# Clamping the forget gates at their eviction, and taking the differences inside fours for two heads behind the scans

**Profiler page.** One profiled execution on the slowest core, in us unless ns is written; L12 is line 12 of the kernel. 1 busy time (PEld: TensorE's weight loads), 2 busy tenths in 40 slices (PEclk: granted clock), 3 DMA queues, 4 the chain that ended last, 5 costly groups with the idle time before them and its releaser, 6 DMA issues.

```text
span 1632.8 us, 25994 instructions
## 1 busy us (share of the span) xinstructions
PE 1547.6 (95%) x10450; PEld 1483.6 (91%) x10450; DVE 927.1 (57%) x1727; ACT 653.4 (40%) x1190; POOL 900.8 (55%) x391
## 2 busy tenths in 40 slices
PE   7899999999999889999898999999999997999997
PEld 7899989998999789999888999889899996999996
DVE  4874774256866854422447748643477668544224
ACT  5434443344434343433344344343444433433233
POOL 6555453444455557666754554444445455566764
PEclk9999999999999989999999999999999999999999
DMA  8333443333545334444433335433345353354442
GB/s 278 116 116 117 164 167 118 121 128 118 171 144 161 112 93 153 149 150 149 135 105 115 117 104 198 145 114 122 118 149 167 106 166 94 116 152 147 154 144 83
DMA packets 66256, 223.60 MB, mean 137 GB/s; under 512 B 8024, under 2 KB 12632, under 8 KB 66136
## 3 DMA queue, kind: packets, MB, share of 16 engines
q1 hardware_dynamic: 66136, 221.93, 42.4%
HBM read 206.33 MB, written 15.58 MB: 136 GB/s over the span
## 4 chain that ended last, share of the span: by engine, by line
PE 84%; DVE 11%; ACT 2%; issue 2%; DMA 1%; SPq 0%; DVEq 0%; ACTq 0%
PE gps L1207 24%; PE gps L1208 23%; PE gps L1209 23%; PE xp L1433 2%; PE xp L1370 1%; PE xp L1435 1%; DVE mix L940 1%; PE xp L1348 1%; DVE rs L1099 1%; DMA raw<-in_w 1%; PE xp L1422 1%; DVE mix L828 1%; PE xp L1329 1%; PE xp L1339 1%; DVE mix L1134 1%
## 5 line engine op out<-in xcount | busy, mean ns | idle before, releaser
L570 POOL TENSOR_TENSOR wlo<-raw,whi 128x1024 fp32r<-128x1024 f32 x362 | 879.7, 2432 | 703.8 <-ACT whi L591 432.6
L1207 PE MATMUL gps<-xh,whi 128*128 128x320 f32 x2000 | 644.4, 322 | 43.3 <-DVE xl L1144 22.7
L1208 PE MATMUL gps<-xl,whi 128*128 128x320 f32 x2000 | 626.7, 313 | 0.0
L1209 PE MATMUL gps<-xh,wlo 128*128 128x320 f32 x2000 | 626.4, 313 | 0.0
L591 ACT ACTIVATE whi<-raw 128x1024 fp32r<-128x1024 f32 x258 | 273.0, 1058 | 501.7 <-PE gps L1209 447.6
L1207 PEld LDWEIGHTS gps<-xh,whi 128*128 128x128 f32 x2000 | 384.1, 192 | 51.7 <-issue 29.6
L1208 PEld LDWEIGHTS gps<-xl,whi 128*128 128x128 f32 x2000 | 384.2, 192 | 3.2 <-issue 0.4
L1209 PEld LDWEIGHTS gps<-xh,wlo 128*128 128x128 f32 x2000 | 383.3, 192 | 0.0
L1207 PE MATMUL gps<-ah,whi 128*128 128x320 f32 x640 | 200.5, 313 | 0.6
L1208 PE MATMUL gps<-al,whi 128*128 128x320 f32 x640 | 198.7, 310 | 0.0
L1209 PE MATMUL gps<-ah,wlo 128*128 128x320 f32 x640 | 198.7, 310 | 0.0
(11 more groups left out here) (279 smaller groups left out, 1827.3 us busy)
## 6 DMA issues: line engine op xcount, KB each, us to landing
raw<-in_w SPq DMA_DIRECT2D x362, 512.0 KB, 3.6
s<-in_st SPq DMA_DIRECT2D x24, 512.0 KB, 4.5
out_ss<-s SPq DMA_DIRECT2D x24, 512.0 KB, 2.7
con<-in_cst SPq DMA_DIRECT2D x4, 526.0 KB, 6.1
out_sp<-pst SPq DMA_DIRECT2D x24, 64.0 KB, 2.6
mix<-in_x SPq DMA_DIRECT2D x4, 320.0 KB, 5.6
out_y<-mix SPq DMA_DIRECT2D x8, 160.0 KB, 1.9
ee<-in_cst SPq DMA_DIRECT2D x1, 224.0 KB, 4.8
```

The source lines that it names most:

```text
L570: nc.gpsimd.tensor_tensor(wlo[:, c % RING, :, :], raw[:, c % RING, :, :], whi[:, c % RING, :, :].bitcast(F32), ALU.subtract).then_inc(lo_d ...
L1207: M(out, hi, xhi, start=start, stop=False)
L1208: M(out, hi, xlo, start=False, stop=False)
L1209: return M(out, lo, xhi, start=False, stop=stop)
```

**Timings so far.**

| what | before |
|---|---|
| median of three runs | 1632.7 us (1632.21 to 1633.67) |
| profiled execution, its own time | 1634.62 us |
| profiled execution, span | 1632.8 us |
| mean granted TensorE clock | 0.975 |
| TensorE (PE) busy | 1547.6 us, 95% |
| weight loads (PEld) busy | 1483.6 us, 91% |
| VectorE (DVE) busy | 927.1 us, 57% |
| ScalarE (ACT) busy | 653.4 us, 40% |
| GpSimd (POOL) busy | 900.8 us, 55% |
| chain that ended last | PE 84%, DVE 11%, ACT 2%, issue 2%, DMA 1% |

**Computes.**

```python
fc = heads(f_c, H_C)
kc = (1.0 - lbh) * jax.nn.sigmoid(-fc)
log_f = jnp.log1p(-jnp.minimum(kc, GATE_CLAMP))
hC, Sh1 = _gla_chunked(jax.nn.silu(heads(q_c, H_C)), kc, heads(i_c, H_C), log_f, Sh0)
# inside _gla_chunked, for each chunk:
Bc = jnp.cumsum(gc, axis=1)
diff = jnp.where(causal, Bc[:, :, None] - Bc[:, None, :], 0.0)
A = jnp.einsum('bthk,bshk,btshk->bhts', qc, kc, jnp.where(causal, jnp.exp(diff), 0.0))
```

**Modification.** The exponential of a forget-gate tile goes to its PSUM bank instead of the SBUF tile. VectorE reads it there twice: once for the key (as before, from SBUF) and once more with the clamp, into the place where the logarithm is taken. The clamp at the head of c_log is gone. The subtraction at the head of each c_first is gone too; each c_log does it for its two heads in one instruction behind the two scans.

```diff
@@ -165,8 +165,8 @@
 
 BEFORE = "before"
 PHASES = {
-    "c_log": (("dve", BEFORE), ("act", 0), ("dve", 1)),
-    "c_first": (("dve", BEFORE), ("act", 0), ("dve", 1)),
+    "c_log": (("act", BEFORE), ("dve", 0)),
+    "c_first": (("act", BEFORE), ("dve", 0)),
 
     "c_level": (("pe", BEFORE), ("dve", 0), ("act", 1), ("dve", 0), ("dve", 2)),
     "c_last": (("pe", BEFORE), ("dve", 0), ("act", 1), ("dve", 0), ("dve", 2)),
@@ -645,8 +645,10 @@
                 act.wait_ge(dve_part, seconds[0])
                 if a == "oA":
                     nc.scalar.activation(za[:, 2, b, :], t, ACT.Exp).then_inc(tile_free["act"], 1)
+                elif a == "fC":
+                    nc.scalar.activation(gps[g % BANKS][:, 0:T], t, ACT.Exp, scale=-1.0).then_inc(act_part, 1)
                 else:
-                    nc.scalar.activation(t, t, ACT.Exp, scale=-1.0 if a == "fC" else 1.0).then_inc(act_part, 1)
+                    nc.scalar.activation(t, t, ACT.Exp).then_inc(act_part, 1)
 
             def phase(stage, n, h, k, layer, done):
 
@@ -809,7 +811,10 @@
                 act_parts[0] += 1
                 dve.wait_ge(act_part, act_parts[0])
                 if a == "fC":
-                    V.tensor_scalar(zc[:, 1, b, :], t, oml[:, layer, b:b + 1], None, ALU.mult).then_inc(tile_free["dve"], 1)
+                    ps = gps[g % BANKS][:, 0:T]
+                    V.tensor_scalar(zc[:, 1, b, :], ps, oml[:, layer, b:b + 1], None, ALU.mult)
+                    V.tensor_scalar(z12[:, 0, b, :], ps, oml[:, layer, b:b + 1], CLAMP, ALU.mult,
+                                    ALU.min).then_inc(tile_free["dve"], 1)
                 else:
                     V.tensor_tensor(zc[:, 0 if a == "qC" else 3, b, :], gps[g % BANKS][:, 0:T], t,
                                     ALU.mult).then_inc(tile_free["dve"], 1)
@@ -927,17 +932,14 @@
 
             def phase(stage, n, h, k, layer, done):
 
-                if stage == "c_log" and k == 0:
-                    done(V.tensor_scalar(z12[:, 0, 2 * h:2 * h + 2, :], zc[:, 1, 2 * h:2 * h + 2, :], CLAMP, None, ALU.min))
-                elif stage == "c_log":
+                if stage == "c_log":
 
                     for hd in (2 * h, 2 * h + 1):
                         last = V.tensor_tensor_scan(zc[:, 2, hd, :], c_("scan"), z12[:, 0, hd, :], 0.0, ALU.mult, ALU.add)
-                    done(last)
-                elif stage == "c_first" and k == 0:
-                    b = zc[:, 2, h, :].rearrange("p (b m) -> p b m", m=4)
-                    z = z12[:, 0, h, :].rearrange("p (b m) -> p b m", m=4)
-                    done(V.tensor_tensor(z, b, b[:, :, 0:1].to_broadcast([P, T // 4, 4]), ALU.subtract))
+                    link(last)
+                    b = zc[:, 2, 2 * h:2 * h + 2, :].rearrange("p h (b m) -> p h b m", m=4)
+                    z = z12[:, 0, 2 * h:2 * h + 2, :].rearrange("p h (b m) -> p h b m", m=4)
+                    done(V.tensor_tensor(z, b, b[:, :, :, 0:1].to_broadcast([P, 2, T // 4, 4]), ALU.subtract))
                 elif stage == "c_first":
                     V.tensor_tensor(z12[:, 0, h, :], z12[:, 0, h, :], zc[:, 0, h, :], ALU.mult)
                     done(V.tensor_tensor(z12[:, 1, h, :], z12[:, 1, h, :], zc[:, 1, h, :], ALU.mult))
```

**Forecast.** TensorE, busy 95%, was taken to bound the kernel. About 5 us of waits and 1.5 us of clock in each of two layers summed to 13, so 1632.7 - 13 = 1619.7 us; range 1613 to 1628.

**Effect.** Run time stayed within half a per cent, down by 0.32%.

The kernel after takes 1627.4 us (median of 20 runs, 1621.8 to 1631.9), the kernel before beside it 1632.9 us (1628.8 to 1636.2). The ratio is 0.9968, with a 95% interval of 0.9956 to 0.998: a gain of 5.5 us where 13 were forecast. The time lies inside the forecast range. The profiled execution after took 1631.92 us itself (span 1630.1 us), at the slow end of its 20 runs, so the two traces alone show a gain of 2.7 us.

A forecast was written before the change was run, and what follows sets the result against it.

The forecast's parts named there:

- it stands still 11.4 us: TensorE waits six times over two layers for L814, which frees its bank, because the DVE queue runs behind.
- the products would be held in its place: c_first: products L942 and L943 held in turn as L940 was; a slot costs about 4.5 us instead of 5.6.
- a c_log slot would fall from 6.1 to between 4.5 and 5.4 us: c_log: clamp and logarithm wait go; the paired difference adds 0.9 us or ends when GpSimd does.
- the sum: Likeliest case: 2 x (5 + 1.5) = 13 us over two layers, for waits and clock, giving 1619.7 us.
- its way to the slower side: Scans and products each held 2.4 us, extra PSUM reads; DVE queue 0.5 us later in twelve stages: 1638 us; slower 0.06.
- nearly all the standing still would end: TensorE near the change: with three banks of slack, about 5 us won in each layer.
- this wait as what would make the gain small: TensorE's first level stage needs the last product; 1628 us if most of the wait moves there.
- 3 us for the clock: Clock recovers as standing still ends: 1.5 us back of some 3.3 in each of two layers.
- the 1.7 us that the sum priced between 80 and 90 us: After 3.5 us of standing still in 70 to 80, clock 0.83 in the next 10 us, a loss of 1.7 us.
- The low end of its range: Whole program: 1613 us if all of the clock's share comes back.

The follow-up runs named there:

- the clamp alone: Kernel after with the subtraction back at the head of each c_first stage, so only the clamp is moved to the eviction: 1632.2 us, ratio 0.9998.
- the differences alone: Kernel before with only the subtraction moved behind the scans, for two heads at once, the clamp staying in c_log: 1631.0 us, ratio 0.9998.

**Why the prediction was right in direction and too large.**

The prediction said: TensorE is the bound, and near the change it stands still 11.4 us because VectorE's queue is late in freeing PSUM banks. **Right.** With GpSimd's subtraction cut short beside those stages, the kernel before lost all of these waits and took 1611.6 us instead of 1633.6.

It said that a difference of 320 elements takes 2.52 us because GpSimd's subtraction holds it, and that the products would be held in its place. **Right, but for the last of the four c_first stages.** The first product went from 0.49 to 2.51 us. A c_first slot, from one eviction's last instruction to the next, cost 5.63 us before and 4.23 after (forecast 4.5). In the last stage both products were held, 2.51 and 2.66 us, since there three subtractions follow one another without a gap, and the slot grew from 5.58 to 6.42 us.

It said that a c_log slot would fall from 6.1 to between 4.5 and 5.4 us. **Too much.** It fell to 5.75 us (6.16 before). With the clamp gone, ScalarE's logarithm was ready early, and the scans started inside the subtraction: 3.57 us a pair instead of 1.54. The difference of 0.82 us came behind them, where the sum had hoped that it might hide in the hold. The prediction named the held scans only in its way to the slower side, and left them out of this price.

It said that nearly all the standing still would end, 5 us in each layer. **This is the step that failed.** TensorE's waits fell from 11.6 to 9.0 us, 2.6 us over both layers. At the banks 4.4 us stayed, and 4.1 us came up at the head of the level stages, which need the last product of the last c_first stage. The prediction named this wait as what would make the gain small, with 1628 us as the time, but did not count it in the likeliest case. In both kernels those stages start 0.15 us behind that product, so it sets when TensorE leaves mixer C, and it was ready only 2.9 us earlier in layer 1. With the two subtractions beside it cut short, this wait fell to 0.4 us, and TensorE got past mixer C (the ends of weight slots 5 and 30) 3.7 us sooner still; the kernel took 1624.4 us instead of 1627.4, with intervals that overlap.

It added 3 us for the clock. **Missed over the program.** Near the change more came back than that: from the end of weight slot 5 to the end of slot 30 TensorE was 8.0 us quicker over both layers, 2.6 of it waits. But the 1.7 us that the sum priced between 80 and 90 us (0.83, then 1.00) were hardly a loss of their own, by the traces: at the lower clock TensorE came just in time for the last product, and at the full one it waited for it. And other stretches fell, such as 1160 to 1180 us from 1.00 to 0.94, so that of the 8.0 us 2.7 were left in the trace, and the mean was 0.977 in the runs of both kernels. In the trace slot 30 of layer 1 starts 3.2 us earlier and slot 29 of layer 2 5.8 us earlier, but slot 78 of layer 1 only 2.0 us and slot 89 of layer 2 only 2.6.

Its way to the slower side had the scans and products held and added this to the queue, 1638 us. They were held, but in the place of the clamp and the difference, so the queue did not become later. The low end of its range, 1613 us if all of the clock's share comes back, does not follow from its terms: 2 x (5 + 3.3) is 16.6 us, which gives 1616.

**The main cause of the measured outcome:** the change takes out instructions whose length was mostly a hold by GpSimd's 2.4 us subtraction, and the hold passes to the instructions behind them, the scans and the products. What is won is what is left over: in layer 1 nothing in the first c_log stage, 0.4 us in the second and 1.4 us in each of three c_first stages, less 0.8 us in the last. That is about 3.7 us, and TensorE got past this stretch 3.8 us sooner. Two numbers show the cause. With the subtractions cut short the kernels before and after take 1611.6 and 1613.3 us, no difference beyond their intervals, and TensorE gets past mixer C equally early in both. And the holds that are left in the kernel after cost it 14 us, 1627.4 against 1613.3. Each half of the change alone shows no gain in its median: the clamp alone gave 1632.2 us and the differences alone 1631.0, beside 1631.7 for the kernel before.

The Trainium skill, on the page "SBUF — State Buffer", section "Who interferes with whom", says that a VectorE instruction with two SBUF inputs contends with a GpSimd instruction that reads SBUF, as does one in a 2-port mode with any, and that whoever starts first keeps the shared port pair for its whole instruction. The traces agree: the products and the scans (two SBUF inputs) grew from 0.49 to 2.51 and from 1.54 to 3.57 us, while the eviction's product, which reads PSUM and SBUF, took 0.48 us at 81.81 us, with a subtraction running. The clamp, with one SBUF input, was held too, 2.51 us for 0.57; in which mode it ran, no trace shows. The same section says that the order of issue decides who blocks; here GpSimd's subtraction starts 0.24 us ahead of the held instruction in most of the stages, because VectorE's own rounding of the weights, two instructions earlier, sets it off.

What stays open: how much of the clock elsewhere belongs to the change. In the traces TensorE got past mixer C 4.4 us sooner with the clamp alone, 2.2 us with the differences alone and 8.0 us with both, but the medians moved by nothing, nothing and 5.5 us. The mean clock of the runs was lower with the halves, 0.9758 and 0.9751, than in the kernels before and after, 0.977, which gives the direction; why it was lower, no run shows.

**What to carry to other kernels.**

Where a short instruction of VectorE has the length of a GpSimd instruction that began just ahead of it, its price is the hold. Before taking it out, look at what comes next in the queue: if that also works on SBUF alone, expect it to inherit the hold, as the scans and products did here; the time was won at the GpSimd instruction (shortened here; moving it was not tried). And when a queue has been behind, follow it to the last result that the bounding engine needs from it, and ask how much earlier that result comes: a wait taken away at one place can come up there, and where the bounding engine runs at a low clock it may be bound there already without a wait.

**What the runs showed of the hardware.**

- A scan of VectorE with two SBUF inputs is held like a two-input product: 3.57 us a pair behind a subtraction of 2.41 us, 1.62 us behind one of 0.46 us.
- Little of a held product's work is done beside the subtraction: the first product of a c_first stage, started at 72.55 us, ends at 75.06, 0.34 us behind the subtraction's end at 74.72, and free it takes 0.49.
- A tensor-scalar from PSUM to SBUF, 128x320, took 0.55 us, with a subtraction running (39.94 us) and without (44.61); the same from SBUF took 0.39 us free and 0.86 held.
- A waiting time taken from TensorE at one place raised the granted clock there, while the mean clock of the program stayed at 0.977.
- With nearly all of the waits at mixer C gone, TensorE's busy time fell as well: 8.5 us of waits and 8.4 us of busy time in the kernel after with the subtractions cut short.
